# A mixer head whose first W_in slab is split by GpSimd, with x copied by halves and routing loads moved

## The diff under test

Slab 0 of W_in comes as four transfers, one for each quarter and each with its own semaphore. GpSimd makes both parts of these four quarters, a copy and then the subtraction; ScalarE splits only from quarter 4 on, and no longer waits for ring slots 8 and 9 ahead of it. Each token tile of x is copied in two halves, the first on ScalarE and the second on VectorE, and TensorE waits for both halves of a tile. ScalarE copies the banks to `xres` after its two halves. The four routing loads are requested after the wait for the last low part of slab 1 and ahead of the request for slab 3, instead of behind the other small loads.

```diff
--- before.py
+++ after.py
@@ -337,6 +337,7 @@
         gain_free = sem("gain_free")
         slab_loaded = [sem(f"slab_loaded{k}") for k in range(RING)]
         last_part_in = sem("last_part_in")
+        first_part_in = [sem(f"first_part_in{q}") for q in range(4)]
         slab_credit = sem("slab_credit")
         NORMS = 2
         squared = sem("squared")
@@ -349,6 +350,7 @@
         hT_mm = sem("hT_mm")
         hT_ready = sem("hT_ready")
         hi_done = sem("hi_done")
+        first_hi_done = sem("first_hi_done")
         lo_done = sem("lo_done")
         quarter_mm = sem("quarter_mm")
         in_mm = sem("in_mm")
@@ -433,7 +435,7 @@
 
         def loads_up_to(slot, n):
 
-            return sum(3 if m in (FULL + 1, FULL + 2) else 1 for m in range(n + 1) if m % MIX_RING == slot)
+            return sum(3 if m in (FULL + 1, FULL + 2) else 1 for m in range(1, n + 1) if m % MIX_RING == slot)
 
         MIX_LOADS = [loads_up_to(slot, MIX_SLABS - 1) for slot in range(RING)]
 
@@ -500,18 +502,15 @@
                 sp.dma_start(g_attn[:, :], norm_attn[L, :].rearrange("(p c) -> p c", c=KD)).then_inc(first_gain_in, 16)
 
                 pass_begins(sp, p0, 0)
-                sp.dma_start(ring[0][:, :].rearrange("q (c n) -> q c n", c=KD), w_in_v[:, :, 0:W]).then_inc(slab_loaded[0], 16)
+                for qc in range(4):
+                    sp.dma_start(ring[0][:, QW * qc:QW * qc + QW].rearrange("q (c n) -> q c n", c=2),
+                                 w_in_v[:, 2 * qc:2 * qc + 2, 0:W]).then_inc(first_part_in[qc], 16)
                 sp.dma_start(gain_b[:, 0:6, :].rearrange("q g d -> q (g d)"),
                              qk_gain[L, :, :].rearrange("g d -> (g d)").partition_broadcast(P)).then_inc(smalls_in, 16)
                 sp.dma_start(gain_b[:, 6, :], idx_k_gain[L, :].partition_broadcast(P)).then_inc(smalls_in, 16)
                 sp.dma_start(dlam[:, :, :].rearrange("q g d -> q (g d)"),
                              diff_lambda[L, :, :].rearrange("g d -> (g d)").partition_broadcast(P)).then_inc(smalls_in, 16)
                 sp.dma_start(subln[:, :], diff_subln_gain[L, :].partition_broadcast(P)).then_inc(smalls_in, 16)
-                sp.dma_start(w_route[:, :, 0:NG], w_group[L, :, :].rearrange("(p c) n -> p c n", c=KD)).then_inc(smalls_in, 16)
-                sp.dma_start(w_route[:, :, NG:NR], w_router[L, :, :].rearrange("(p c) n -> p c n", c=KD)).then_inc(smalls_in, 16)
-                sp.dma_start(b_route[:, 0:NG], b_group[L, :].partition_broadcast(P)).then_inc(smalls_in, 16)
-                sp.dma_start(b_route[:, NG:NR], b_router[L, :].partition_broadcast(P)).then_inc(smalls_in, 16)
-
                 for n in range(1, MIX_SLABS):
                     if n == FULL + 3:
 
@@ -538,6 +537,11 @@
                         sp.wait_ge(gain_free, L + 1)
                         sp.dma_start(g_ffn[:, :], norm_ffn[L, :].rearrange("(p c) -> p c", c=KD)).then_inc(gain_in, 16)
                     slab = ring[k][:, :].rearrange("q (c n) -> q c n", c=KD)
+                    if n == 3:
+                        sp.dma_start(w_route[:, :, 0:NG], w_group[L, :, :].rearrange("(p c) n -> p c n", c=KD)).then_inc(smalls_in, 16)
+                        sp.dma_start(w_route[:, :, NG:NR], w_router[L, :, :].rearrange("(p c) n -> p c n", c=KD)).then_inc(smalls_in, 16)
+                        sp.dma_start(b_route[:, 0:NG], b_group[L, :].partition_broadcast(P)).then_inc(smalls_in, 16)
+                        sp.dma_start(b_route[:, NG:NR], b_router[L, :].partition_broadcast(P)).then_inc(smalls_in, 16)
                     if n < FULL:
                         sp.dma_start(slab, w_in_v[:, :, W * n:W * n + W]).then_inc(slab_loaded[k], 16)
                     elif n == FULL:
@@ -619,7 +623,8 @@
                     for t, h in HT_ORDER[n]:
                             if h == 0 and n == 0:
 
-                                pe.wait_ge((xs_act, xs_dve)[t], L + 1)
+                                pe.wait_ge(xs_act, NT * L + t + 1)
+                                pe.wait_ge(xs_dve, NT * L + t + 1)
                             elif h == 0:
                                 pe.wait_ge(xs_mixed, NT * L + t + 1)
                             for c in range(4):
@@ -957,20 +962,13 @@
                     nc.scalar.activation(w_hi[:, n % QBUFS, 0:w], ring[slot_of(n // 4)][:, w * (n % 4):w * (n % 4) + w], ACT.Copy).then_inc(hi_done, 1)
 
 
-                pass_begins(act, p0, 8)
-                pass_begins(act, p0, 9)
-                for n in range(LEAD):
-                    split_hi(n)
-
                 act.wait_ge(combined, p0 * PAIRS + 1)
-                for h in range(2):
-                    last = nc.scalar.activation(chunked(xs[:, 0, :, P // 2 * h:P // 2 * h + P // 2]),
-                                                bank[h][:, :].rearrange("q (p c) -> q p c", c=KD), ACT.Copy)
-                last.then_inc(xs_act, 1)
-                x_out(0)
-
-                act.wait_ge(xs_dve, L + 1)
-                x_out(1)
+                for t in range(NT):
+                    nc.scalar.activation(chunked(xs[:, t, :, 0:P // 2]),
+                                         bank[2 * t][:, :].rearrange("q (p c) -> q p c", c=KD), ACT.Copy).then_inc(xs_act, 1)
+                for t in range(NT):
+                    act.wait_ge(xs_dve, NT * L + t + 1)
+                    x_out(t)
                 act.wait_ge(x_act, NT * (L + 1))
                 roots_of_squares(0, qkv_flat[:, 0:D])
 
@@ -979,7 +977,7 @@
                     if n % 4 == 3:
                         chunk_out(n // 4, 0)
                         chunk_out(n // 4, 1)
-                    if n + LEAD < QUARTERS:
+                    if QBUFS <= n + LEAD < QUARTERS:
                         split_hi(n + LEAD)
 
                 def chunk_out(s, t):
@@ -1126,9 +1124,16 @@
         @block.gpsimd
         def _(pool):
             with pool.Fori(0, DEPTH) as L:
-                for n in range(QUARTERS):
-
-                    pool.wait_ge(hi_done, QUARTERS * L + n + 1)
+                for n in range(QBUFS):
+
+                    wait_apart(pool, first_part_in[n], 16 * (L + 1))
+                    whole = ring[0][:, QW * n:QW * n + QW]
+                    nc.gpsimd.tensor_copy(w_hi[:, n, :], whole).then_inc(first_hi_done, 1)
+                    pool.wait_ge(first_hi_done, QBUFS * L + n + 1)
+                    nc.gpsimd.tensor_tensor(w_lo[:, n, :], whole, w_hi[:, n, :].bitcast(F), ALU.subtract).then_inc(lo_done, 1)
+                for n in range(QBUFS, QUARTERS):
+
+                    pool.wait_ge(hi_done, (QUARTERS - QBUFS) * L + n - QBUFS + 1)
                     w = QW if n // 4 != FULL else 2 * TAIL
                     nc.gpsimd.tensor_tensor(w_lo[:, n % QBUFS, 0:w], ring[slot_of(n // 4)][:, w * (n % 4):w * (n % 4) + w],
                                             w_hi[:, n % QBUFS, 0:w].bitcast(F), ALU.subtract).then_inc(lo_done, 1)
@@ -1176,10 +1181,9 @@
 
 
                 dve.wait_ge(combined, p0 * PAIRS + 1)
-                for h in range(2):
-                    last = v.tensor_copy(chunked(xs[:, 1, :, P // 2 * h:P // 2 * h + P // 2]),
-                                         bank[2 + h][:, :].rearrange("q (p c) -> q p c", c=KD))
-                last.then_inc(xs_dve, 1)
+                for t in range(NT):
+                    v.tensor_copy(chunked(xs[:, t, :, P // 2:P]),
+                                  bank[2 * t + 1][:, :].rearrange("q (p c) -> q p c", c=KD)).then_inc(xs_dve, 1)
                 norm(0, g_attn)
```

## What the kernel has to compute

```python
def mixer_sublayer(x, ...):
    hn = rms_norm(x, norm_g)
    proj = hn @ w_in                      # 1024 x 6728
    (qa, ka, va, qb, kb, vb, qi, ki, wi, q1, q2, k1, k2, vc, ga, gb, gc) = jnp.split(proj, split_points(), axis=-1)
    qa = norm_rope(qa..., qk_gain[0], cos, sin)       # and so on for ka, qb, kb, q1, q2, k1, k2
    o_a = moba_attention(...); o_b = dsa_attention(...); o_c = diff_attention(...)
    merged = sigmoid(ga) * (o_a @ w_proj_a) + sigmoid(gb) * (o_b @ w_proj_b) + sigmoid(gc) * (o_c @ w_proj_c)
    return x + merged @ w_out

def reference(x, ...):
    for l in range(DEPTH):                # 2 layers
        x = mixer_sublayer(x, ...)
        hn = rms_norm(x, norm_ffn[l])
        x = x + hier_moe(hn, w_group[l], b_group[l], w_router[l], b_router[l],
                         w_e_gate[l], w_e_up[l], w_e_down[l])   # top group, top 2 of 8 experts in it
    return x
```

## Baseline

| what | value |
|---|---|
| median of three runs | 1626.86 us |
| span of the profiled execution | 1624.3 us |
| busy share PE, DVE, ACT, POOL | 90%, 35%, 25%, 21% |
| 20 to 30 us: PE, DVE, ACT, POOL busy | 10.00, 9.70, 6.76, 6.48 us |
| 40 to 50 us: PE, DVE, ACT, POOL busy | 10.00, 9.36, 5.70, 9.50 us |
| 50 to 60 us: PE, DVE, ACT, POOL busy | 5.19, 9.85, 3.18, 9.74 us |
| issue of the four routing loads, second layer | from 797.95, 798.68, 801.02 and 805.41 us, lasting 0.55, 2.16, 4.21 and 0.34 us |
| table setup on VectorE (lines 1190 to 1198) starts, first and second layer | 27.11 and 830.36 us |

### Profiler output for the unedited kernel

How to read it: one execution, slowest core, us unless ns; L and a number is a source line. 1 busy time by engine, 2 the same in 40 slices (tenths; PEclk the granted TensorE clock), 3 DMA queues, 4 the chain that set the end, 5 groups by cost and what they waited for, 6 DMA issues and landing times.

```text
span 1624.3 us, 18840 instructions
## 1 busy us (share of the span) xinstructions
PE 1464.8 (90%) x6992; PEld 838.7 (52%) x6992; DVE 575.0 (35%) x1022; ACT 399.6 (25%) x640; POOL 342.1 (21%) x148
## 2 busy tenths in 40 slices
PE   7888779899999999999987896888999999999997
PEld 5666657644443443443466675676344344444343
DVE  5986755511111111111179766563111111111111
ACT  4444434410100100100164553434010010010010
POOL 5754546300000000000077454371000000000000
PEclk9998979999999999999999998999999999999999
DMA  6422516879999999999434233187899999999980
GB/s 212 156 104 105 207 60 259 336 297 407 417 418 406 417 419 406 417 420 403 151 119 155 104 143 118 60 325 296 364 417 420 406 418 418 405 419 417 405 357 27
DMA packets 71255, 479.40 MB, mean 295 GB/s; under 512 B 11920, under 2 KB 12944, under 8 KB 46352
## 3 DMA queue, kind: packets, MB, share of 16 engines
q1 hardware_dynamic: 70464, 477.86, 72.8%
q10 hardware_dynamic: 720, 0.63, 0.1%
HBM read 477.42 MB, written 1.05 MB: 295 GB/s over the span
## 4 chain that ended last, share of the span: by engine, by line
issue 50%; PE 30%; POOL 16%; DVE 2%; DVEq 1%; ACT 1%; POOLq 0%; ACTq 0%
POOL w_lo L1133 16%; PE bank L858 14%; PE bank L888 7%; PE bank L846 4%; PE bank L898 4%; DVE qkv L1540 1%; PE bank L634 1%; DVEq L1414 1%; PE bank L635 1%; PE bank L636 1%; PE bank L870 0%; DVE qkv L1412 0%; ACT qkv L1116 0%; DVE qkv L1406 0%; POOLq L1131 0%
## 5 line engine op out<-in xcount | busy, mean ns | idle before, releaser
L1133 POOL TENSOR_TENSOR w_lo<-ring,w_hi 128x1024 fp32r<-128x1024 f32 (+1 forms) x144 | 341.9, 2393 | 763.1 <-ACT w_hi L957 762.8
L858 PE MATMUL bank<-ring,qkv 128*64 128x512 f32 x2048 | 446.5, 594 | 0.0
L858 PEld LDWEIGHTS bank<-ring,qkv 128*64 128x64 f32 x2048 | 144.2, 137 | 277.9 <-issue 274.1
L888 PE MATMUL bank<-ring,qkv 128*64 128x512 f32 x1024 | 226.8, 594 | 11.1 <-ACT qkv L1116 11.1
L634 PE MATMUL bank<-w_hi,h_hi 128*128 128x512 f32 (+1 forms) x448 | 185.7, 415 | 10.1 <-ACT qkv L1000 7.5
L1540 DVE TENSOR_TENSOR qkv<-qkv,bank 128x512 f32<-128x512 f32 x32 | 32.9, 1029 | 426.1 <-PE bank L858 426.1
L635 PE MATMUL bank<-w_lo,h_hi 128*128 128x512 f32 (+1 forms) x448 | 179.3, 400 | 0.0
L636 PE MATMUL bank<-w_hi,h_lo 128*128 128x512 f32 (+1 forms) x448 | 178.4, 398 | 0.0
L957 ACT ACTIVATE w_hi<-ring 128x1024 fp32r<-128x1024 f32 (+1 forms) x144 | 143.7, 1014 | 76.5 <-PE bank L636 65.1
L888 PEld LDWEIGHTS bank<-ring,qkv 128*64 128x64 f32 x1024 | 84.5, 137 | 132.8 <-issue 132.8
L846 PEld LDWEIGHTS bank<-gates,xs 128*128 128x128 f32 x1024 | 122.5, 196 | 18.5 <-issue 14.4
(11 more groups left out here) (179 smaller groups left out, 1214.6 us busy)
## 6 DMA issues: line engine op xcount, KB each, us to landing
ring<-w_e_up SPq DMA_DIRECT2D x64, 2048.0 KB, 12.9
ring<-w_e_gate SPq DMA_DIRECT2D x64, 2048.0 KB, 12.1
ring<-w_e_down SPq DMA_DIRECT2D x62, 2048.0 KB, 9.8
ring<-w_in SPq DMA_DIRECT2D x26, 2048.0 KB, 7.8
ring<-w_out SPq DMA_DIRECT2D x4, 2048.0 KB, 9.0
ring<-w_proj_c SPq DMA_DIRECT2D x4, 1024.0 KB, 7.4
ring<-w_e_down SPq DMA_DIRECT2D x4, 1024.0 KB, 11.4
ring<-w_proj_a SPq DMA_DIRECT2D x4, 512.0 KB, 3.5
```

The lines of the kernel that those rows point to most:

```text
L858: mm = nc.tensor.matmul(bank[4 + m][SLOTS * e:SLOTS * e + SLOTS, :], xgT[:, c, SLOTS * e:SLOTS * e + SLOTS], slab(2 * m + e)[:, W * c:W * ...
L888: mm = nc.tensor.matmul(bank[7 - h][SLOTS * e:SLOTS * e + SLOTS, :], hidT[:, c, SLOTS * e:SLOTS * e + SLOTS], slab(4 + e)[:, D * c + W * h ...
L1133: nc.gpsimd.tensor_tensor(w_lo[:, n % QBUFS, 0:w], ring[slot_of(n // 4)][:, w * (n % 4):w * (n % 4) + w], w_hi[:, n % QBUFS, 0:w].bitcast( ...
```

## Timing with the edit

Slower: a run takes 1.7% more time than it did.

The changed kernel takes 1655.31 us (1652.9 to 1656.35), against 1626.19 us for the kernel before on the same chip: a ratio of 1.017, 95% interval 1.0149 to 1.0191. It is slower, as forecast, but by 29 us and not by 14.

The account below looks back on a forecast made before the run. The mixer head was taken as a strictly ordered relay with VectorE nearly always busy. Roots 7 us later, early start counted, in both layers gave about +14 us: 1640 us, range 1629 to 1651.

Parts of the forecast that it names:

- The price of the late loads: Mixer head: VectorE's setup, waiting for the routing loads, starts near 42.5 us, not 27.1; roots near 49, against 42.1.
- the early start: Layer's start: ScalarE's copy of x no longer stands behind three splits, so TensorE's transposes start 3.6 us earlier.
- the sum: Roots 7 us later, early start counted, in both layers; the four requests take about 3.5 us to issue.
- the pair of 5.10 us: VectorE's table setup: with GpSimd out of splits, a pair like that of 5.10 us takes 0.68.
- the transposes start "3.6 us earlier": Layer's start: transposes of x near 14.3 us instead of 17.9, with this early start counted in the 7 us delay.
- the rotation, and the splits behind the roots, move by the same, in both layers: Behind the roots: the roots' delay of 7 us passes on unchanged in each layer, about +14 us.

## Review

### Why the prediction had the right sign and half the size

Two words first. The roots are ScalarE's square roots of the first slab's sums of squares, which VectorE needs for its rotation; a turn is TensorE's transposes of a group that VectorE has rotated.

**The cause was named rightly.** The prediction said that VectorE's table setup waits on one semaphore for all eight small loads, that four of them now leave only after slab 1's last low part, and that this is worth more than the earlier transposes. With those four loads put back alone the changed kernel took 1632.2 us instead of 1655.3, and the kernel before with that move alone took 1653.3 us against 1627.6. That is the main cause of the measured outcome: 23 of the 29 us go when it is undone. With the loads left late but counted on a semaphore of their own the time was 1634.1 us, so it is VectorE's wait, 17.16 us in the first layer, and not the transfers.

**The price of the late loads was nearly right.** Forecast were roots near 49 us in the first layer against 42.1, with the early start counted; measured were 46.87. The four requests took 2.5 us (34.97 to 37.45), not the 3.5 of the sum, which no row of the kernel before shows, and the last landed at about 40.2. The setup then ran unhindered, as forecast: the pair of 5.10 us took 0.69. Without the early start of 3.6 us the sum charges the loads with about 10.6 us a layer, 21 in all. Measured were 23 us when the loads were put back in the changed kernel, 26 when they alone were moved in the kernel before, and 21 when they were put back in a changed kernel that also requests slab 2 only behind the layer's first transposes (1647.8 and 1627.1 us). In that last comparison 7.3 of the 21 fell in the first layer and 13.8 in the second.

**The step that failed: the transposes start "3.6 us earlier", counted off the time to the end, in both layers.** The sum took 7.2 us off for it. In place of that, the changed kernel with the four loads put back was 4.7 us slower than the kernel before, and this error of 12 us is most of the 15 between forecast and measurement. The head start failed in each layer in its own way.

In the first layer the transposes came 4.1 us earlier, but the relay behind them gave that back. With the loads put back and slab 2 held, TensorE's first turn came at 56.58 us instead of 61.21, its second at 76.23 instead of 77.06, and its fourth at 101.60 instead of 99.70. Between the first two turns VectorE's work fell under GpSimd's subtractions, four of them in an unbroken run from 62.64 us: its pair for the sums of squares took 3.06 us instead of 1.29 and its pair of the rotation 5.11 instead of 2.95. TensorE waited 7.60 us ahead of the second turn instead of 1.05, and its clock was low behind that wait.

In the second layer the head start never was. The transposes came 2.7 us later, counted from the end of the first layer: TensorE's pause between its last matmul and its first transpose grew from 6.82 to 9.51 us. GpSimd, having split slab 0 during the last experts, had set free the request for slab 2 at 821.3 us, just where the layer's loop starts anew; VectorE then stood 5.97 us for its next instruction instead of 3.19. With slab 2 held back until the transposes were done VectorE's pause was 3.13 us, TensorE's 7.18, and the time 1647.8 us. At this point the term is already wrong by 6 us. It shows too that there was never much to win: with the DMA engines quiet and both copies done TensorE still starts 7.2 us after its last matmul, so that ScalarE's three splits ahead of the copy, on which the change aims, were hidden in the second layer.

**A smaller miss: "the rotation, and the splits behind the roots, move by the same, in both layers".** Against the kernel before, the delay in the first layer was 4.8 us at the roots, 2.6 at the first turn, 6.4 at the second and 9.2 at the fourth, and the experts ran 8.8 us late. Two things made it grow. First, while ScalarE waits for the sums TensorE works off its quarters, so that ScalarE then makes three splits in a row and GpSimd four subtractions in a row (69.89 to 80.56 us), all under VectorE's second rotation, for which TensorE waits 7.62 us instead of 1.05. Second, TensorE's clock falls behind such a wait. Stretches of the changed kernel, 80 to 85 and 85 to 90 us (PE, PEld, DVE, ACT and POOL busy with their instructions, granted clock, DMA share, GB/s):

```profile
80.00:85.00 5.00, 1.52 (x7) 1.53 (x8) 4.47 (x8) 0.38 (x1) 0.56 (x1) 0.50 0.02 5
85.00:90.00 5.00, 5.00 (x16) 3.98 (x15) 4.78 (x6) 1.77 (x3) 2.38 (x1) 0.55 0.00 0
```

The same stretches of the kernel before:

```profile
80.00:85.00 5.00, 5.00 (x23) 4.14 (x23) 4.93 (x3) 2.13 (x2) 5.00 (x3) 1.00 0.12 32
85.00:90.00 5.00, 4.06 (x18) 3.01 (x17) 4.85 (x5) 1.60 (x3) 3.12 (x2) 1.00 1.01 384
```

At a granted clock of 0.50, that is 1.2 GHz, behind the idle time, the eight transposes took 1.97 us; at 1.00, 2.4 GHz, they took 1.09. The Trainium skill, in "TensorE: Matmul & The Clock Gate", Part 1, says that the gate's default is the halved clock and that activity releases it; by that rule a wait on another engine costs more than its length, and the rows agree.

But this growth is not a price of the late loads alone. The kernel with the loads put back and slab 2 held has it too, and against that kernel the changed one is 7.2 to 7.4 us late at the roots, at every turn and at the last matmuls of the first layer: there the delay did move on unchanged. From the roots to the fourth turn the kernel before takes 57.6 us in both layers; the other kernels take 59.8 to 64.3, whether their roots come earlier or later than its own.

**The sides add up.** With the loads put back and slab 2 held together the kernel took 1627.1 us, a ratio of 0.9993 (0.9976 to 1.0011) to the one before. The rest of the change is worth nothing, though its head start is real in the first layer. Part of that is lost to contention already ahead of the roots: in the kernel with the loads put back alone VectorE's setup started 3.9 us earlier, but under five subtractions of GpSimd in an unbroken run, where a small copy took 2.39 us instead of 0.18, and the roots came 1.2 us earlier. By the first turn this kernel was 3.4 us ahead of the kernel before, by the fourth 2.6 us behind it. A reduction took 1.28 us for its pair whether GpSimd worked or not, and a tensor_tensor pair of 512 columns with both inputs in SBUF 5.29 or 1.29. That is what the Trainium skill states in "SBUF — State Buffer", Who interferes with whom: a VectorE instruction with two SBUF inputs contends with a GpSimd instruction that reads SBUF, copies in a two-port mode do too, and tensor_reduce never does on trn2.

**What stays open.** Between the second layer's fourth turn and the end the delay grew from 26.1 to 30.1 us; the runs don't say why. With slab 2 held this late growth was absent, so part of the 7.5 us that the hold gave may be the chance course of the clock and of the contention. Why the kernel before alone gets from the roots to the fourth turn in 57.6 us was not tested. And that the instructions' packets are what VectorE waited for is inferred from the pauses with and without slab 2 in flight; the trace doesn't tie a packet to an engine.

### What to carry to other kernels

Before a load is moved to a later place, list everyone who waits on its semaphore: a counter shared by several loads makes each waiter wait for the last of them, whatever it needs. Where engines hand work round in strict order, count a head start only by what is left of it at the end of the relay: here 4.6 us at the first turn were lost by the fourth, since VectorE's work fell under an unbroken run of GpSimd and TensorE's clock was low behind its wait. And an engine freed earlier will trigger its next transfer earlier, so look at what runs at that moment, above all at a loop's start.

### What the runs showed that was not expected

- At the start of the second layer, behind the loop's jump, VectorE's first instruction came 3.1 to 3.2 us after its last with no 2 MB transfer requested there (four kernels), and 5.8 to 6.0 us with one in flight (three kernels). TensorE's pause was 6.8 to 7.2 us and 9.5 to 10.1 us.
- In the changed kernel the routing loads needed 2.5 us of issue and 2.3 to 3.1 us to land, ahead of slab 3. In the kernel before, behind a slab in flight, the issue of one of them alone took up to 4.21 us.
- The cast of a quarter (128 x 1024) took 1.04 us on GpSimd, as long as ScalarE's copy of it (1.05).
